# Third block of a three-block network: gating the scan output in two halves, splitting the branch merge, and batching the grid norms

**Profile.** How to read it: one execution, slowest core, us unless ns; L and a number is a source line. 1 busy time by engine, 2 the same in 40 slices (tenths; PEclk the granted TensorE clock), 3 DMA queues, 4 the chain that set the end, 5 groups by cost and what they waited for, 6 DMA issues and landing times.

```text
span 2177.4 us, 31406 instructions
## 1 busy us (share of the span) xinstructions
PE 2048.2 (94%) x13402; PEld 1822.4 (84%) x13402; DVE 1119.2 (51%) x1992; ACT 721.3 (33%) x1173; POOL 88.8 (4%) x128
## 2 busy tenths in 40 slices
PE   6999999989999999999988999999999897889997
PEld 6999788979999999887978999865557686779996
DVE  5774244338766776334427775133433544227674
ACT  4333213434334333223334333123324123004442
POOL 0000008000000000005200000000000000000000
PEclk9999998999999999999899999978999999899999
DMA  8554221125653765232007663211011122144440
GB/s 323 216 191 174 78 97 59 39 99 209 218 194 137 266 242 188 83 116 78 20 20 291 245 231 144 78 39 39 20 54 69 71 97 78 78 155 169 180 174 20
DMA packets 44379, 287.44 MB, mean 132 GB/s; under 512 B 5072, under 2 KB 6224, under 8 KB 12880
## 3 DMA queue, kind: packets, MB, share of 16 engines
q1 hardware_dynamic: 34704, 252.72, 31.6%
q10 hardware_dynamic: 9536, 32.70, 4.2%
HBM read 284.36 MB, written 1.05 MB: 131 GB/s over the span
## 4 chain that ended last, share of the span: by engine, by line
PE 90%; DVE 4%; ACT 3%; DMA 1%; issue 1%; ACTq 0%; DVEq 0%; SPq 0%
PE ps L587 89%; PE ps L1027 1%; DMA pl<-in_p_layers 1%; DVE rstd L1688 0%; DMA ring<-in_w_last 0%; DVE hT L1694 0%; DVE wl L1757 0%; DVE hl L1761 0%; PE ps L759 0%; ACT L1425 0%; DVE qk L1939 0%; PE ps L800 0%; DVE xdt L2204 0%; ACT L1526 0%; ACT prn L1421 0%
## 5 line engine op out<-in xcount | busy, mean ns | idle before, releaser
L587 PE MATMUL ps<-hh,wh 128*128 128x256 f32 x1760 | 507.3, 288 | 22.1 <-DVE hl L1761 21.4
L587 PE MATMUL ps<-hl,wh 128*128 128x256 f32 x1760 | 503.3, 286 | 0.0
L587 PE MATMUL ps<-hh,wl 128*128 128x256 f32 x1760 | 503.0, 286 | 0.0
L587 PEld LDWEIGHTS ps<-hh,wh 128*128 128x128 f32 x1760 | 342.2, 194 | 26.3 <-issue 23.0
L587 PEld LDWEIGHTS ps<-hl,wh 128*128 128x128 f32 x1760 | 343.5, 195 | 0.0
L587 PEld LDWEIGHTS ps<-hh,wl 128*128 128x128 f32 x1760 | 343.3, 195 | 0.0
L1757 DVE TENSOR_TENSOR wl<-ring,wh 128x1024 fp32r<-128x1024 f32 x220 | 259.0, 1219 | 28.6 <-ACT wh L1280 28.5
L587 PE MATMUL ps<-xh,dh 128*128 128x256 f32 x880 | 249.1, 283 | 0.9 <-DVE xl L1781 0.9
L587 PE MATMUL ps<-xl,dh 128*128 128x256 f32 x880 | 249.0, 283 | 0.0
L587 PE MATMUL ps<-xh,dl 128*128 128x256 f32 x880 | 249.0, 283 | 0.0
L587 PE MATMUL ps<-hT,ring 128*128 128x256 f32 (+1 forms) x768 | 232.9, 452 | 3.4 <-ACT cpad L1563 2.5
(11 more groups left out here) (379 smaller groups left out, 2637.5 us busy)
## 6 DMA issues: line engine op xcount, KB each, us to landing
ring<-in_w_layers SPq DMA_DIRECT2D x168, 1024.0 KB, 4.9
ring<-in_w_last SPq DMA_DIRECT2D x73, 1024.0 KB, 4.8
mod_w<-in_w_mod ACTq DMA_DIRECT2D x48, 512.0 KB, 4.2
bias<-in_cl ACTq DMA_DIRECT2D x1, 1152.0 KB, 20.7
cs<-in_cs ACTq DMA_DIRECT2D x1, 1088.0 KB, 8.7
xT<-in_xT ACTq DMA_DIRECT2D x1, 1024.0 KB, 10.2
ctxT<-in_ctxT ACTq DMA_DIRECT2D x1, 1024.0 KB, 10.5
out_x<-hT ACTq DMA_DIRECT2D x1, 1024.0 KB, 4.8
```

Source lines behind the costliest of these rows:

```text
L587: return te.matmul(out, lhsT, rhs, start=start, stop=stop, skip_group_check=group)
```

**Timings so far.**

| | before |
|---|---|
| time, median of 3 runs (lowest to highest) | 2167.66 us (2162.72 to 2169.21) |
| time of the profiled execution | 2179.18 us |
| its span in the trace | 2177.4 us |
| TensorE (PE) busy | 2048.2 us, 94% |
| TensorE weight loads (PEld) busy | 1822.4 us, 84% |
| VectorE (DVE) busy | 1119.2 us, 51% |
| ScalarE (ACT) busy | 721.3 us, 33% |
| granted TensorE clock, mean | 0.955 |

**Computes.**

```
h = modulate(rms_norm(x, norm1), shift1, scale1);  u = h @ w_in
# window attention -> ya; grid attention -> yg, whose queries and keys are normed per head first:
qg = apply_rope(rms_norm(q, c_q_norm));  kg = apply_rope(rms_norm(k, c_k_norm))
# state-space scan (forward and backward, 16 heads in 2 groups), gated and normed:
y  = yf + yb + xs * d_skip
ys = rms_norm(y * silu(z), norm_g)                 # mean over all 1024 columns
# merge of the three branches
ga, gb, gc = split(sigmoid(u_gates), 3)
m = ga * (ya @ w_oa) + gb * (ys @ w_ob) + gc * (yg @ w_oc)
x = x + gate1 * (m @ w_out)
x = x + gate2 * conv_ffn(modulate(rms_norm(x, norm2), shift2, scale2))
return rms_norm(x, final_norm)
```

**Modification.**

- The scan's two groups of 512 columns are treated apart. Group 0 needs no `diag_sum` after the 24th; it is added, multiplied by silu(z) and squared (`first_half`) behind steps 25 and 27 of the scan. Only group 1 is left for `gated`, and the root, the scaling and the transposes go by tile of 128 tokens. silu(z) is taken at the start of the scan.
- The merge products of the two attention branches (`ac`, 8 matmuls for an output tile) are split from those of the scan branch (`b`, 8 matmuls). Four of the `ac` steps stand before and between the transposes.
- Ring slots of the merge are released by pairs of tiles or with the last use of a unit, no longer by halves. The sigmoids of the attention gates come before that of the scan gate, and the matmuls of the merge no longer wait for them.
- `grid_norm`, five times square, sum, logarithm and exponential, becomes one square step, three sums and one logarithm and exponential over 1536 columns; it stands at units 1 to 6 and two rotary steps are moved.

```diff
-EXTRA = {0: ("rope", 1), 1: ("grid_norm", 0), 2: ("rope", 2), 3: ("grid_norm", 1), 4: ("rope", 3), 5: ("grid_norm", 2), 6: ("rope", 9),
-         7: ("grid_norm", 3), 8: ("rope", 4), 9: ("grid_norm", 4), 10: ("rope", 5), 11: ("rope", 6), 12: ("rope", 7)}
+EXTRA = {0: ("rope", 1), 1: ("norm_square",), 2: ("rope", 2), 3: ("norm_sum", 0), 4: ("norm_sum", 1), 5: ("norm_sum", 2), 6: ("norm_scale",),
+         7: ("rope", 3), 8: ("rope", 9), 9: ("rope", 4), 10: ("rope", 5), 11: ("rope", 6), 12: ("rope", 7)}
...
     DIAG += ([("diag", _h + 1)] if _h < 31 else []) + [("diag_sum", _h)]
-SCAN = [("cb",)] + [("carry", i) for i in range(8)] + [("rows",)] + DIAG + [("gated",)] + [("y_turn", j) for j in range(KT)]
+    DIAG += {25: [("first_half", 0)], 27: [("first_half", 1)]}.get(_h, [])
+SCAN = [("z_silu",), ("cb",)] + [("carry", i) for i in range(8)] + [("rows",)] + DIAG
...
+MERGE = [("ac", m) for m in range(4)]
+for _m in range(KT):
+    MERGE += [("b", _m)] + ([("ac", _m + 4)] if _m < 4 else [])
+MERGE_AT = {step: i for i, step in enumerate(MERGE)}
+TURNS = [("y_turn", j) for j in range(KT)]
+TAIL = MERGE[:2] + TURNS[:4] + MERGE[2:3] + TURNS[4:] + MERGE[3:]
...
     if i < 36:
-        return s.mg, 12 * ((i - 28) // 4) + 12
+        hf, part = divmod(i - 28, 4)
+        return s.mg, MERGE_AT[("ac", 4 * hf + 3) if part < 2 else ("b", 4 * hf + 2 * part - 3)] + 1
...
# TensorE
         def y_turn(j):
-            te.wait_ge(s.yn_last, 1)
...
             for ti in range(2):
+                te.wait_ge(s.yn_last, ti + 1)
...
-        te.wait_ge(s.yst, KT)
-        te.wait_ge(s.gsig, 3)
-        for hf in range(2):
...
+        def ac(m_i):
+            if m_i >= 4:
+                te.wait_ge(s.mg_v, MERGE_AT["ac", m_i - 4] + 1)
+            o = slice(m_i % 4 * P, m_i % 4 * P + P)
+            for side, y in ((0, b.yaT), (1, b.ygT)):
+                w = three(merge_unit(m_i, side), 4)
+                for k in range(4):
+                    m = mm(ps[4 + m_i % 4][:, side * T:(side + 1) * T], w[:, k, o], y[:, k, :], start=k == 0, stop=k == 3)
+            m.then_inc(s.mg, 1)
+
+        def scan_part(m_i):
+            te.wait_ge(s.yst, KT)
...
+        te.wait_ge(s.gpe, 32)
+        te.wait_ge(s.lmv, 32)
...
# ScalarE
+        def norm_square():
+            sc.wait_ge(s.lpe, 14)
+            act(b.nrm[:, 0, :], b.kr[:, 1, :], ACT.Square)
+            act(b.nrm[:, 1:3, :].rearrange("p a b -> p (a b)"), b.q8[:, 4:8, :].rearrange("p a b -> p (a b)"), ACT.Square).then_inc(s.gsq, 1)
+
+        def grid_sum(g):
+            sc.wait_ge(s.gnm, g + 1)
+            act(b.nrm[:, g, :], ps[7][:, :], ACT.Copy).then_inc(s.grt, 1)
+
+        def norm_scale():
+            sc.wait_ge(s.grt, 3)
+            act(b.nrm[:, :, :], b.nrm[:, :, :], ACT.Ln, bias=EPS6, scale=1.0 / HD).then_inc(s.grt, 1)
+            sc.wait_ge(s.grt, 4)
+            act(b.nrm[:, :, :], b.nrm[:, :, :], ACT.Exp, scale=-0.5).then_inc(s.grt, 1)
...
         def gated():
-            sc.wait_ge(s.gpe, 8)
-            act(b.zs[:, :, :], b.zs[:, :, :], ACT.Silu).then_inc(s.zsilu, 1)
-            sc.wait_ge(s.yz, 1)
+            act(b.ready[:, :], b.eps[:, 0:1], ACT.Sqrt)
+            sc.wait_ge(s.yz, 3)
             for ti in range(2):
-                act(b.zs[:, ti, :], b.y[:, ti, :], ACT.Square, accum_out=b.st4[:, ti:ti + 1]).then_inc(s.own_a, own.one())
-            settle()
-            act(b.st4[:, 2:4], b.st4[:, 0:2], ACT.Sqrt, bias=EPS6, scale=1.0 / DM).then_inc(s.yrt, 1)
+                y_square(1, ti).then_inc(s.own_a, own.one())
+                settle()
+                act(b.st4[:, 6 + ti:7 + ti], b.st4[:, 4 + ti:5 + ti], ACT.Sqrt, bias=b.st4[:, 2 + ti:3 + ti], scale=1.0 / DM).then_inc(s.yrt, 1)
...
-        for br in range(3):
+        for br in (0, 2, 1):
...
# VectorE
+        def first_half(ti):
+            ve.wait_ge(s.ds, 24)
+            ve.wait_ge(s.zsilu, 1)
+            settle()
+            y_sum(0, ti)
+            settle()
+            y_gate(0, ti)
```

More of the change, by code:

```diff
@@ L248, in proj_taken @@
     return {"xbc": (s.xpad, i + 1), "z": (s.gpe, i + 1), "dt": (s.ssm_v, 1), "cumsum": (s.ssm_v, 4), "ctx": (s.h0, i + k + 1)}[name]
-TURN_LIST = [step for step in BOTH_ORDER if (step[0] == "turn" and step[1] < 10) or step[0] in ("b_join", "rope", "grid_norm")]
+TURN_LIST = [step for step in BOTH_ORDER if (step[0] == "turn" and step[1] < 10) or step[0] in ("b_join", "rope", "norm_sum")]
 TURN_AT = {step: g for g, step in enumerate(TURN_LIST)}
@@ L258, in turn_taken @@
     return {"turn": (s.xev, i + 1), "b_join": (s.b_join, i + 1), "rope": (s.rope, ROPES.index(i) + 1 if name == "rope" else 0),
-            "grid_norm": (s.grt, 2 * i + 2)}[name]
+            "norm_sum": (s.grt, i + 1)}[name]
 DIAG = [("diag", 0)]
@@ L264 @@
     DIAG += ([("diag", _h + 1)] if _h < 31 else []) + [("diag_sum", _h)]
-SCAN = [("cb",)] + [("carry", i) for i in range(8)] + [("rows",)] + DIAG + [("gated",)] + [("y_turn", j) for j in range(KT)]
+    DIAG += {25: [("first_half", 0)], 27: [("first_half", 1)]}.get(_h, [])
+SCAN = [("z_silu",), ("cb",)] + [("carry", i) for i in range(8)] + [("rows",)] + DIAG
 GATE_PROJ = [("gate_proj", i) for i in range(8, 32)]
-SCAN_ORDER = spread(SCAN[:-9], GATE_PROJ) + SCAN[-9:]
+SCAN_ORDER = spread(SCAN, GATE_PROJ)
+MERGE = [("ac", m) for m in range(4)]
[4 more added lines that the diff above has]
+TAIL = MERGE[:2] + TURNS[:4] + MERGE[2:3] + TURNS[4:] + MERGE[3:]
 SIGNALS = """loaded loaded_mix loaded_last loaded_wide zeroed out square norm_sum norm_root h hh hl hi lo gu sg hid down x
@@ L333, in place @@
         keep.put(n, [P, k])
-    keep.put("st4", [P, 4])
+    keep.put("st4", [P, 8])
     bias_at = keep.at
@@ L437, in place @@
     r.put("b_otok", [P, 2, DM])
-    r.put("nrm", [P, 2, 512])
+    r.put("nrm", [P, 3, 2 * T])
     r.put("turned", [P, 2, T])
@@ L465, in place @@
     r.put("mT", [P, KT, T])
-    r.put("prod", [P, 2, T])
+    r.put("prod", [P, 4, T])
     ends.append(r.at)
@@ L994, in turn_bank @@
             return ps[7]
[L996 to L1000, removed]
+        def grid_sum(g):
+            bank = turn_bank(("norm_sum", g))
+            te.wait_ge(s.gsq, 1)
+            mm(bank[:, :], heads, b.nrm[:, g, :]).then_inc(s.gnm, 1)
         def rope(j):
@@ L1007, in rope @@
             elif 4 <= j < 8:
-                te.wait_ge(s.gn, j - 2)
+                te.wait_ge(s.gn, 2)
             mm(bank[:, 0:T], column(b.cs, CS, "rot"), src).then_inc(s.rot, 1)
@@ L1124, in ctx @@
             m.then_inc(s.h0_mm, 1)
-        both = {"grid_norm": grid_norm, "rope": rope, "b_score": b_score, "b_flip": b_flip, "b_apply": b_apply, "b_join": b_join,
+        both = {"norm_sum": grid_sum, "rope": rope, "b_score": b_score, "b_flip": b_flip, "b_apply": b_apply, "b_join": b_join,
                 "xbc": xbc, "z": z_proj, "turn": turn, "dt": dt_proj, "cumsum": cumsum, "ctx": ctx}
@@ L1185, in y_turn @@
             for ti in range(2):
+                te.wait_ge(s.yn_last, ti + 1)
                 m = te.transpose(ps[j % 4][:, ti * P:(ti + 1) * P], b.y[:, ti, j * P:(j + 1) * P], ident)
             m.then_inc(s.yfl, 1)
-        scan = {"gate_proj": gate_proj, "cb": cb, "carry": carry, "rows": rows, "diag": diag, "diag_sum": diag_sum, "y_turn": y_turn}
+        scan = {"gate_proj": gate_proj, "cb": cb, "carry": carry, "rows": rows, "diag": diag, "diag_sum": diag_sum}
         for name, *args in SCAN_ORDER:
@@ L1192, in last, with merge_unit @@
                 scan[name](*args)
-        te.wait_ge(s.yst, KT)
-        te.wait_ge(s.gsig, 3)
-        for hf in range(2):
[L1198 to L1213, removed]
+        def merge_unit(m_i, part):
+            u = unit_of("merge", DEPTH, m_i // 4 * 4 + part)
+            landed(te, s, u)
+            return b.ring[u % SLOTS][:, :]
+        def ac(m_i):
[9 more added lines that the diff above has]
+            te.wait_ge(s.yst, KT)
+            if m_i >= 4:
+                te.wait_ge(s.mg_v, MERGE_AT["b", m_i - 4] + 1)
+            w = three(merge_unit(m_i, 2 + m_i % 4 // 2), KT)[:, :, m_i % 2 * P:m_i % 2 * P + P]
+            for k in range(KT):
+                m = mm(ps[m_i % 4][:, 0:T], w[:, k, :], b.ysT[:, k, :], start=k == 0, stop=k == KT - 1)
+            m.then_inc(s.mg, 1)
+        te.wait_ge(s.gpe, 32)
+        te.wait_ge(s.lmv, 32)
+        tail = {"ac": ac, "b": scan_part, "y_turn": y_turn}
+        for name, m_i in TAIL:
+            tail[name](m_i)
         for m_i in range(KT):
@@ L1220, in last @@
             for k in range(KT):
+                te.wait_ge(s.mt_last, max(k + 1, 5) if m_i == 0 else KT)
                 m = mm(ps[m_i % 4][:, 0:T], half(u, m_i % 2)[:, k, :], b.mT[:, k, :], start=k == 0, stop=k == KT - 1)
@@ L1514, in last, with grid_sum @@
             e.then_inc(s.lpe, 1)
[L1516 to L1520, removed]
-            sc.wait_ge(s.lpe, 14)
[L1522 to L1526, removed]
+        def norm_square():
+            sc.wait_ge(s.lpe, 14)
```

(89 more changed lines are left out.)

**Effect.** Change in run time: -1.4%.

| | before | after |
|---|---|---|
| time, median of 4 runs (lowest to highest) | 2167.05 us (2162.72 to 2169.21) | 2140.43 us (2128.11 to 2143.27) |
| ratio after / before (95% interval) | | 0.9857 (0.9811 to 0.9904) |
| time and span of the profiled execution | 2179.18, 2177.4 us | 2143.27, 2141.5 us |

The changed kernel is faster by 26.6 us. The medians divided give 0.9877, inside the interval of the table. The two spans differ by more, 35.9 us, although the third block starts at the same time in both (VectorE clears `cpad` at 1423.44 and 1423.45 us), so the span is split at four events: this clearing, the last copy into `ygT` (end of the heads, the attention units), the start of the last `diag_sum`, and the first `w_out` matmul.

What follows compares the result with a forecast made beforehand. TensorE was taken to bound the kernel; gains of 9 us (gated output), 2 (sigmoids, transposes), 8 (weights), 3 (clock) and 1 (norm) summed to 23 us, giving 2145 us, range 2135 to 2156.

Steps and rivals of the forecast that it cites:

- The wait for the gated scan output: End of third block: TensorE's 10.5 us wait, first tile there after about 4.5 us, products filling 3.4; 9 us off.
- sixteen attention products at 0.214 us each fill 3.4 us: Merge products put into the wait for the gated scan output; claimed to fill 3.4 us of about 4.5 us.
- The wait of 8.0 us for weights: Merge, between its halves: TensorE's wait for weight units was to go whole, 8 us, because units are released early.
- Transposes and the wait for the sigmoids: Before the merge, which waited for sigmoids ending at 1853.9 us; with products between the transposes, 2 us gained.
- The lower clock behind the long waits: After each long wait TensorE's granted clock was lower for some us; 1.6 us each, twice that, 3 us gained.
- The batched norm: Heads: removes waits of 4.6 us, but its logarithm and exponential hold ScalarE some 6 us; 1 us gained.
- ScalarE was to be held in one piece for some 6 us: Slower case: this and added scan steps make TensorE wait, clock halved over some 60 us; 30 us more; slower 0.03.
- the halving that was to do much of the rest: Gating chain: half of adds (four took 2.48 us), products and squares goes into the scan; first tile after about 4.5 us.
- the sum of 23 us: Whole kernel: total gain counted from gated output, sigmoids, weights, lower clock and batched norm, 23 us.

**Why the prediction was right, and which terms were mis-sized.**

The prediction was 2145 us with a range of 2135 to 2156 us; 2140.43 us was measured. The main cause is the one it named: TensorE no longer stands still at the end of the third block. From the last scan step to the first `w_out` matmul the kernel took 84.58 us before and 59.45 us after. With this whole end put back and all else left changed the kernel took 2160.95 us: 20.5 us came back, of the 26.6 us that the change had brought. What the single parts are worth, below, is read from this stretch in one trace each; the medians of the kernels with one or two parts put back lay between 2139.68 and 2142.13 us, around the changed kernel's 2140.43, so that the kernel's time shows none of them alone.

- **The wait for the gated scan output was to shrink by 9 of its 10.5 us, by a shorter gating chain and by products in its place.** It vanished, mostly by the products. With all transposes put ahead of the products the stretch grew by 5.95 us; with the adds, products and squares of the gating put back whole it grew by 0.01 us; with both by 8.72 us. The term that failed is "sixteen attention products at 0.214 us each fill 3.4 us". Each product of the source stands in the trace as two matmuls: the 128 products of the merge are 256 there. The sixteen products are four rows of eight matmuls, and they lasted from 1827.09 to 1835.32 us, 8.2 us, the first eight of them at the lower clock. The whole, unhalved gating was done 0.75 us before them, so halving it bought nothing here. Products of 8.2 us would not have filled all of the 10.5 us: with no products in front and nothing halved TensorE waited 6.9 us, so some 3.6 us went with the rest of the shortening (root and scaling by token tile, a table load of 1.28 us taken out of the chain, the first group's adds begun before the last step), which no run put back alone. The merge in the chain of waits of the kernel before (start, duration, engine, line, matmuls), and the stretch of its transposes (start and end, length, busy time and count of PE, PEld, DVE, ACT and POOL, granted clock, DMA share, GB/s):

```profile
1854.00 29.55 PE ps L587 x128
...
1891.49 29.58 PE ps L587 x128
```

```profile
1848.80:1854.00 5.20, 3.66 (x16) 3.28 (x17) 3.47 (x8) 5.18 (x4) 0.00 (x0) 0.50 0.00 0
```

- **The wait of 8.0 us for weights was to go whole, because units are released early.** The size was right, the reason only a part. With the late release put back alone the stretch grew by 1.73 us. With late release, merge by halves and the wait for all four units of a half together it grew by 10.54 us, 7.83 us of it waiting and the rest mostly lower clock. So it is the new order of the merge and the asking for each unit alone that make the release point nearly harmless; which of the two does more no run shows, nor whether early release would have been enough in the old order.
- **Transposes and the wait for the sigmoids were to bring 2 us.** The transposes filled 5.2 us until the merge began (1848.8 to 1854.0 us); after, they are two rows of 1.04 us between products: 3.1 us. Of these, 1.54 us was TensorE standing still (the sigmoids ended at 1853.90 us), and the rest was the clock at its lower level (0.50, the last row above), which this term had not named.
- **The lower clock behind the long waits was to give back 3 us.** Of the 25.1 us, waits of 10.5, 8.0 and 1.0 us (the last ahead of `w_out`) and 3.1 us at the transposes leave 2.5 us for it. That is a remainder, not a measurement.
- **The batched norm was to bring 1 us net.** In waits that was so: TensorE stood still 7.7 us with single norms and 6.8 us with the batch in the same 134 us of the heads. But the granted clock stayed higher, 0.97 and 1.00 in the two later stretches against 0.91 and 0.90 with the norms put back one by one, where the heads took 4.3 us more. This is not firm: in two of the seven traces with the batch the clock fell too, and the heads took 259.3 instead of some 254.6 us.
- **The scan had no term in the sum.** It took 4.05 us less. The longer list of steps moved the gate projections, and one of them now covers a wait of 1.9 us, behind which the next projection had taken 4.86 instead of 3.72 us, in part at the lower clock (0.75). In the kernel before with only this spacing and the batched norm the scan took 147.8 us, as in the changed kernel; so this gain was a side effect of how the list is spread.
- **ScalarE was to be held in one piece for some 6 us, and added steps might make TensorE wait.** The piece measured 5.7 us (1500.57 to 1506.23 us) and cost TensorE no wait above 1.4 us.

Norm and spacing together, without the new end, made the kernel 0.9962 times the kernel before (0.9928 to 0.9996), about 8 us. With the 20.5 us of the end that is more than the 26.6 us measured, by less than the spread of the runs. That the sum of 23 us came so near is in part luck: the products fill more than twice what was counted, the halving that was to do much of the rest was worth nothing behind them, and the gain of the scan was not foreseen.

**What to carry to other kernels.**

When the engine that sets the end waits for a chain on other engines, first look for work of its own that does not need the chain's result and put it into the wait; measure the chain against that work before shortening the chain, since behind enough work a shorter chain is worth nothing. Count such work in rows of the trace and not in calls of the source. For a ring of buffers, look at what stands between the release and the first use of what comes next, and not at the point of release alone (late release cost 1.73 us here by itself, and 10.54 us together with a merge by halves that asks for four units at once): let the consumer ask for each unit alone, and late.

**What the runs showed of the hardware that was not expected.**

- The same code in the same place ran at different clocks. With identical instructions the heads took 254.5 to 254.8 us in five traces and 259.3 us in two; in one of these the stretch from 62 to 102 us after the block's start had a granted clock of 0.84, against 0.97 in the changed kernel, with no more waiting (2.95 us idle against 4.10 us). What decides it is not settled by these runs. The Trainium skill, "TensorE: Matmul & The Clock Gate", "Part 1: The HAM clock gate", says of the clock's rise after a kernel's start that it varies from run to run, the same kernel showing different counts of slow matmuls. No run here repeats the trace of one kernel; what these traces show is a difference of 4.7 us in a stage in the middle, between kernels with the same instructions there.
- Behind a wait of only 1.5 us stood the lower level: the first eight products behind the last scan step took 3.22 us where the next took 1.89 us (clock 0.61 over 4.43 us). Before the wait the clock was 1.00, over the 9.4 us from 1815.00 to 1824.40 us.
- Every logarithm and exponential of the norms pays for a table of its own. ScalarE's timeline of the batched norm after:

```profile
1500.57 1.28 ACT L1545 ACT_TABLE_LOAD   x1
1501.87 1.57 ACT L1545 ACTIVATE nrm<-nrm,eps 128x1536 f32<-128x1536 f32 x1
1503.46 1.28 ACT L1547 ACT_TABLE_LOAD   x1
1504.75 1.48 ACT L1547 ACTIVATE nrm<-nrm 128x1536 f32<-128x1536 f32 x1
```

The two loads take 2.6 of 5.7 us; the five single norms paid such a pair each time. The Trainium skill, "ScalarE: Activation LUTs", section "Table sets: the hidden batching unit", lists a logarithm followed by an exponential as one table load, since one set holds both; this trace does not agree, with a load of 1.28 us ahead of each.
